# Multiplying modulation weights ahead of the own projections in a hybrid decoder step

### Which function is being tuned?

```python
ada = jax.nn.silu(c) @ w_ada[l] + b_ada[l]
sh_m, sc_m, gt_m, sh_f, sc_f, gt_f = jnp.split(ada[:, None, :], 6, axis=-1)
hm = rms_norm(x, g_mix[l]) * (1.0 + sc_m) + sh_m
proj = hm @ w_in[l]
xr, yg, u, v = jnp.split(proj, [D_RG, 2 * D_RG, 2 * D_RG + D_SG], axis=-1)
xc, new_buf = causal_conv(xr, conv_state[l], conv_w[l], conv_b[l])       # width 4
hr, h_last = rg_lru(xc, lru_state[l], ...)     # two gate products, a scan over all tokens
rg_out = hr * jax.nn.gelu(yg)
sg_out = spatial_gate(u, layer_norm(v, ln_v_g[l], ln_v_b[l]), w_s[l], b_s[l])  # per chunk of 128
merged = jnp.concatenate([rms_norm(rg_out, g_rg[l]), rms_norm(sg_out, g_sg[l])], axis=-1)
x = x + gt_m * (merged @ w_out[l])
hf = rms_norm(x, g_ffn[l]) * (1.0 + sc_f) + sh_f
x = x + gt_f * (jnp.square(jax.nn.relu(hf @ w_ff1[l])) @ w_ff2[l])       # 4096 wide
y = rms_norm(x, g_final)
```

### Which lines change?

The pieces of three modulation vectors (`gt_m`, `sc_f`, `sh_f`) are loaded before those of `yg`, `u` and `out`, in other slots, and their products stand earlier in TensorE's program; the projection of `v` goes before the last gate products, and `yg` and `u` behind them. The scale weights of the first norm come in eight pieces of 512 KB used in five turns, not in four of 1 MB. Ten products of a constant at the start of TensorE's program are left out. ScalarE has small instructions (`table_of`) that need a table ahead of the point where it is wanted. The banks and VectorE's order follow.

```diff
+SCALES = [(0, 1), (1, 1), (2, 2), (4, 2), (6, 2)]
+SCALE_OF = [0, 1, 2, 2, 3, 3, 4, 4]
...
-PLACES = [(("sh_m", 0), 2), (("sh_m", 1), 3), (("yg", 0), 0), (("v", 0), 1), (("u", 0), 2),
-          (("gt_m", 0), 3), (("gt_m", 1), 0), (("sc_f", 0), 1), (("sc_f", 1), 2), (("sh_f", 0), 3), (("sh_f", 1), 0),
-          (("out", 0), 1), (("out", 1), 2), (("ff", 0), 4), (("ff", 1), 5), (("ff", 2), 6), (("ff", 3), 3), (("ff", 4), 0),
-          (("ff", 5), 1), (("ff", 6), 2), (("ff", 7), 4), (("ff", 8), 5), (("gt_f", 0), 6), (("ff", 9), 3),
-          (("ff", 10), 0), (("gt_f", 1), 1), (("ff", 11), 2), (("ff", 12), 4), (("ff", 13), 5), (("ff", 14), 6),
-          (("ff", 15), 3)]
+PLACES = [(("sh_m", 0), 2), (("sh_m", 1), 3), (("gt_m", 0), 0), (("gt_m", 1), 1), (("v", 0), 2), (("sc_f", 0), 3),
+          (("sc_f", 1), 0), (("sh_f", 0), 1), (("sh_f", 1), 3), (("yg", 0), 0), (("u", 0), 1), (("out", 0), 3),
+          (("out", 1), 2), (("ff", 0), 4), (("ff", 1), 0), (("ff", 2), 1), (("ff", 3), 5), (("ff", 4), 6),
+          (("ff", 5), 3), (("ff", 6), 2), (("ff", 7), 4), (("ff", 8), 0), (("gt_f", 0), 1), (("ff", 9), 5),
+          (("ff", 10), 6), (("gt_f", 1), 3), (("ff", 11), 2), (("ff", 12), 4), (("ff", 13), 0), (("ff", 14), 5),
+          (("ff", 15), 6)]
...
-                    when_full(sp, f"strip{2 * slot + 1}")
+                    when_full(sp, f"strip{(2, 4)[slot]}")
...
-            for q in range(4):
-                sp.dma_start(ring[q // 2][:, 2048 * (q % 2):2048 * (q % 2) + 2048].rearrange("p (k n) -> p k n", k=KD),
-                             scales_d[q]).then_inc(scales_in[q], 16)
+            def load_scales(q):
+                k0, n = SCALES[q]
+                for k in range(k0, k0 + n):
+                    sp.dma_start(scale_piece(k), scales_d[k]).then_inc(scales_in[q], 16)
+
+            def load_w(i):
+                q, h = i % 4, i // 4
+                sp.dma_start(w_xr[:, 2 * q:2 * q + 2, 256 * h:256 * h + 256], w_xr_d[h, q]).then_inc(w_xr_in[i], 16)
+
+            load_scales(0)
+            load_x(0)
+            load_w(0)
+            load_scales(1)
+            load_x(1)
+            for q in range(1, 4):
+                load_scales(q + 1)
                 load_x(2 * q)
-                sp.dma_start(w_xr[:, 2 * q:2 * q + 2, 0:256], w_xr_d[0, q]).then_inc(w_xr_in[q], 16)
+                load_w(q)
                 load_x(2 * q + 1)
             load(0)
             load(1)
             for q in range(4):
-                sp.dma_start(w_xr[:, 2 * q:2 * q + 2, 256:512], w_xr_d[1, q]).then_inc(w_xr_in[4 + q], 16)
+                load_w(4 + q)
             sp.dma_start(gates[:], gates_d).then_inc(S["gates_in"], 16)
-            load(2)
-            load(3)
+            for n in range(2, 5):
+                load(n)
             sp.dma_start(wsT[:], ws_d).then_inc(S["ws_in"], 16)
             sp.dma_start(ln[:], ln_d).then_inc(S["ln_in"], 16)
             sp.dma_start(bs[:], bs_d).then_inc(S["bs_in"], 16)
-            load(4)
+            for n in range(5, 13):
+                load(n)
             sp.dma_start(x1[:], x1_d).then_inc(S["x1_in"], 16)
-            for n in range(5, len(ORDER)):
+            for n in range(13, len(ORDER)):
...
-            pe.wait_ge(S["consts_set"], 4)
-            for n in range(10):
-                mm(bank_at(7)[:, 0:P], mean_x[:], mean_x[:], start=True, stop=True)
-
...
+            def inputs(j, *ks):
+                for k in ks:
+                    conv_input(j, k)
+
+            pe.wait_ge(S["consts_set"], 8)
             pe.wait_ge(S["silu_ready"], 1)
-            pe.wait_ge(S["consts_set"], 8)
             scale_strips(0)
             scale_turn(0)
-            for q in range(4):
-                conv_input(0, 2 * q)
-                conv_input(0, 2 * q + 1)
-                if q < 3:
-                    scale_strips(q + 1)
-                    conv_input(1, 2 * q)
-                    scale_turn(q + 1)
-                    conv_input(1, 2 * q + 1)
+            scale_strips(1)
+            inputs(0, 0)
+            scale_turn(1)
+            inputs(1, 0)
+            scale_strips(2)
+            inputs(0, 1)
+            scale_turn(2)
+            inputs(1, 1)
+            inputs(0, 2)
+            scale_strips(3)
+            inputs(0, 3)
+            scale_turn(3)
+            inputs(1, 2)
+            scale_strips(4)
+            inputs(1, 3)
+            scale_turn(4)
+            inputs(0, 4, 5)
+            inputs(1, 4)
             sum_x(0)
             sum_x(1)
-            conv_input(1, 6)
+            inputs(1, 5)
             sum_x(2)
-            conv_input(1, 7)
+            inputs(0, 6, 7)
             vector_half("sh_m", 0)
             vector_half("sh_m", 1)
+            inputs(1, 6, 7)
             shift_strips()
-            conv_input(2, 0)
+            inputs(2, 0)
             shift_turn()
-            for k in range(1, 5):
-                conv_input(2, k)
+            inputs(2, 1, 2)
+            vector_half("gt_m", 0)
             pe.wait_ge(S["gates_in"], 16)
             pe.wait_ge(S["consts_set"], 13)
+            inputs(2, 3)
             gate_product("gr", 0, 0)
-            conv_input(2, 5)
+            vector_half("gt_m", 1)
             gate_product("gi", 1, 0)
-            conv_input(2, 6)
-            conv_input(2, 7)
+            inputs(2, 4, 5)
             gate_product("gr", 0, 1)
-            conv_input(3, 0)
-            conv_input(3, 1)
+            inputs(2, 6)
             gate_product("gi", 1, 1)
-            conv_input(3, 2)
-            conv_input(3, 3)
+            inputs(2, 7)
+            vector_half("sc_f", 0)
+            inputs(3, 0, 1, 2, 3)
             gate_product("gr", 0, 2)
-            conv_input(3, 4)
-            conv_input(3, 5)
+            inputs(3, 4)
             gate_product("gi", 1, 2)
-            conv_input(3, 6)
-            conv_input(3, 7)
+            inputs(3, 5, 6, 7)
+            vector_half("sc_f", 1)
+            project_pair("v", 0)
+            project_pair("v", 1)
+            gate_product("gr", 0, 3)
+            vector_half("sh_f", 0)
+            gate_product("gi", 1, 3)
+            v_by_token("vt", 0, CHUNK)
+            v_by_token("vts", CHUNK, TB)
+            vector_half("sh_f", 1)
             project_pair("yg", 0)
             project_pair("yg", 1)
-            gate_product("gr", 0, 3)
-            project_pair("v", 0)
-            gate_product("gi", 1, 3)
-            project_pair("v", 1)
             project_pair("u", 0)
             project_pair("u", 1)
-            v_by_token("vt", 0, CHUNK)
-            v_by_token("vts", CHUNK, TB)
-            vector_half("gt_m", 0)
-            vector_half("gt_m", 1)
-            vector_half("sc_f", 0)
-            vector_half("sc_f", 1)
             mix_tokens("mixs", 1, TB)
             mix_tokens("mix", 0, CHUNK)
-            vector_half("sh_f", 0)
-            vector_half("sh_f", 1)
             sum_own("ss_sg", sq_own, JB, mean_h, {0: (S["sg_sq"], 1)})
-            sum_own("ss_rg", sq_own[:, JB:KD, :], JB, mean_h, {0: (S["rg_sq"], 1)})
 
             claim(pe, "out")
-            pe.wait_ge(S["merged_sg"], JB)
...
+                if k0 == JB:
+                    sum_own("ss_rg", sq_own[:, JB:KD, :], JB, mean_h, {0: (S["rg_sq"], 1)})
...
+            def table_of(func):
+
+                s.activation(unused[:, tables[0]:tables[0] + 1], eps[:], func)
+                tables[0] += 1
+
+            table_of(ACT.Tanh)
             act.wait_ge(S["cond_in"], 16)
...
+            table_of(ACT.Sqrt)
             for i in range(3):
                 when_full(act, f"ss_x{i}")
                 s.activation(rstd_x[:, XG * i:XG * i + XG], bank_of(f"ss_x{i}")[:, 0:XG], ACT.Sqrt, bias=eps[:]
                              ).then_inc(free_of(f"ss_x{i}"), 1)
+            table_of(ACT.Tanh)
 
...
                 s.activation(ig[:, b, 0:SCAN_W], aa[:, b, 0:SCAN_W], ACT.Square).then_inc(S["act_chain"], 1)
+                table_of(ACT.Sqrt)
...
             decays(0)
-            first_tap(2)
             roots(0)
+            table_of(ACT.Tanh)
             gate_values(1)
             decays(1)
+            first_tap(2)
             roots(1)
+            table_of(ACT.Tanh)
             gate_values(2)
             decays(2)
             first_tap(3)
             roots(2)
-            with_shift(YG, YG, T_YG, ACT.Gelu_apprx_tanh, S["yg_scaled"], S["gelu_done"])
+            table_of(ACT.Tanh)
+            with_shift(vT, vT, T_V, ACT.Identity, S["v_scaled"], S["v_done"])
             gate_values(3)
             decays(3)
-            with_shift(vT, vT, T_V, ACT.Identity, S["v_scaled"], S["v_done"])
             act.wait_ge(S["v_done"], 2 * JB)
             act.dma_start(v_d, vT[:]).then_inc(S["v_stored"], 16)
-            roots(3)
             for i, (r, use) in enumerate(((P, "vt"), (TB, "vts"))):
                 when_full(act, use)
                 s.activation(v_tok[0:r, i, :], bank_of(use)[0:r, :], ACT.Copy).then_inc(free_of(use), 1)
```

(127 more changed lines are left out.)

### What does the profiler show before the change?

How to read it: one execution, slowest core, us unless ns; L and a number is a source line. 1 busy time by engine, 2 the same in 40 slices (tenths; PEclk the granted TensorE clock), 3 DMA queues, 4 the chain that set the end, 5 groups by cost and what they waited for, 6 DMA issues and landing times.

```text
span 341.5 us, 5583 instructions; the slowest of 8 cores (336.0 to 341.5 us)
## 1 busy us (share of the span) xinstructions
PE 289.3 (85%) x2122; PEld 240.6 (70%) x2122; DVE 128.2 (38%) x299; ACT 79.3 (23%) x107; POOL 9.6 (3%) x43
## 2 busy tenths in 40 slices
PE   5699995798809795899537699999999999999992
PEld 4356562465506483797225799999999999899992
DVE  1343349164662639235731414411221111121146
ACT  2434550024555553584100013000000000000001
POOL 2000000020000020000100000000000000000000
PEclk9589999699976999899896899999999999999997
DMA  7999999996000004229999999999999999950001
GB/s 153 309 330 341 336 330 312 336 327 232 0 0 0 2 0 140 107 90 316 293 319 349 328 344 342 338 347 338 350 338 337 343 300 344 335 205 0 3 0 65
DMA packets 12170, 79.23 MB, mean 232 GB/s; under 512 B 1376, under 2 KB 3568, under 8 KB 5616
## 3 DMA queue, kind: packets, MB, share of 16 engines
q1 hardware_dynamic: 11824, 78.51, 69.3%
q10 hardware_dynamic: 288, 0.35, 0.3%
q0 software_dynamic: 32, 0.02, 0.0%
HBM read 78.02 MB, written 0.85 MB: 231 GB/s over the span
## 4 chain that ended last, share of the span: by engine, by line
PE 69%; DVE 11%; DMA 8%; ACT 6%; issue 5%; DVEq 1%; ACTq 0%; SPq 0%
PE psum L595 18%; PE psum L611 17%; PE psum L407 12%; DMA ring<-pieces 6%; PE psum L465 5%; PE psum L574 5%; PE psum L454 3%; PE psum L426 3%; DVE xc L907 3%; DMA ring<-scales 2%; PE psum L494 2%; PE psum L386 1%; DVE row L877 1%; DVE rstd_x L864 1%; PE psum L437 1%
## 5 line engine op out<-in xcount | busy, mean ns | idle before, releaser
L407 PE MATMUL psum<-hm,w_xr_sb 128*128 128x344 f32 x192 | 64.1, 483 | 2.1 <-ACT hm L650 1.8
L595 PE MATMUL psum<-hf,ring 128*128 128x138 f32 x512 | 63.2, 280 | 0.0
L595 PEld LDWEIGHTS psum<-hf,ring 128*128 128x128 f32 x512 | 61.5, 189 | 0.8 <-issue 0.8
L611 PE MATMUL psum<-hidden,ring 128*128 128x136 f32 x512 | 61.8, 279 | 0.0
L611 PEld LDWEIGHTS psum<-hidden,ring 128*128 128x128 f32 x512 | 60.4, 190 | 0.2 <-issue 0.2
L407 PEld LDWEIGHTS psum<-hm,w_xr_sb 128*128 128x128 f32 x192 | 38.0, 203 | 25.8 <-issue 10.8
L1108 DVE TENSOR_TENSOR pre<-psum,rs 128x272 f32<-128x272 f32 x16 | 7.1, 442 | 81.8 <-PE psum L595 81.6
L426 PE MATMUL psum<-ring,silu 128*32 128x256 f32 x320 | 21.7, 425 | 11.7 <-DMA ring<-pieces 11.7
L454 PE MATMUL psum<-xc,gates_sb 128*128 128x346 f32 x48 | 17.5, 504 | 15.7 <-ACTq L691 11.5
L767 ACT ACTIVATE sq_own<-x 128x408 f32<-128x408 f32 (+1 forms) x3 | 1.5, 506 | 120.0 <-DVE x L982 120.0
L465 PEld LDWEIGHTS psum<-hm,ring 128*128 128x128 f32 x192 | 24.6, 200 | 3.1 <-issue 2.7
(11 more groups left out here) (141 smaller groups left out, 212.2 us busy)
## 6 DMA issues: line engine op xcount, KB each, us to landing
ring<-pieces SPq DMA_DIRECT2D x32, 1024.0 KB, 20.1
ring<-pieces SPq DMA_DIRECT2D x15, 2048.0 KB, 20.8
xin<-x SPq DMA_DIRECT2D x8, 516.0 KB, 15.8
ring<-scales SPq DMA_DIRECT2D x4, 1024.0 KB, 14.2
w_xr_sb<-w_xr SPq DMA_DIRECT2D x8, 256.0 KB, 20.4
x<-x SPq DMA_DIRECT2D x1, 544.0 KB, 24.0
y<-y_out SPq DMA_DIRECT2D x2, 272.0 KB, 2.3
gates_sb<-gates SPq DMA_DIRECT2D x1, 512.0 KB, 20.8
```

What stands on the lines that cost most here:

```text
L407: last = mm(bank[:, i, :], w_xr[:, k, P * j:P * j + P], hm[:, k, XG * i:XG * i + XG], start=k == 0, stop=k == KD - 1)
L595: last = mm(bank_at(6 + b % 2)[:, EXT * c:EXT * c + EXT], w[:, k, P * c:P * c + P], hf[:, k, :], start=k == 0 and (b > 0 or c == 0), stop= ...
L611: last = mm(out_tile(o), w[:, c, P * o:P * o + P], hidden[:, b % 2, c, :], start=b == 0 and c == 0 and o % 3 == 0, stop=final and c == 1, ...
```

### How long did it take before?

| | |
|---|---|
| time, median of 2 runs | 341.99 us (341.88 to 342.09) |
| profiled execution: time / span of its slowest core | 343.28 us / 341.5 us |
| spans of the eight cores | 336.0 to 341.5 us |
| TensorE matmul busy | 289.3 us (85%) |
| VectorE busy | 128.2 us (38%) |
| ScalarE busy | 79.3 us (23%) |
| moved by DMA | 79.23 MB, mean 232 GB/s |
| ended the waits of the vector halves (L426) | a weight piece, 11.7 us |

### What was predicted before the run?

Where the change acts, the prediction took a wait for weights, not arithmetic, to hold up the kernel before. Its sum was 342 - 25 - 2 - 1 = 314 us, taken as 315, between 309 and 324 us.

### Faster or slower?

Run time went down by 5.3%.

The changed kernel takes 0.9466 (95% interval 0.9429 to 0.9504) of the time of the kernel before. With 342.73 us for the kernel before beside it, that is about 324.4 us (323.2 to 325.7), so 18 us were gained.

The account below looks back on a forecast made before the run.

Parts of the forecast that it names:

- The stall on the weights goes away: Between last projection and output projection: pieces fetched in the 88 to 100 us DMA hole shrink 33.8 us by about 25.
- The tail behind the last projection: Between last projection and output projection: a chain on VectorE and ScalarE remains, estimated at 9 us.
- Moving the `v` projection ahead: Ahead of the last gate products: fills a gap, paying for two feed-forward shift halves before yg; 2 us gained.
- Early tables, shorter first pieces and no constant products: Early 1.28 us table loads and a halved first scale piece, against no warming products and delayed gate products: 1 us together.
- The feed-forward part stays at TensorE's rate: Feed-forward part: stays bound by TensorE, busy 115.00 of 115.00 us at full clock, with its pieces earlier still.
- The way to the other side, a slower kernel: In-order queue holds yg, u and output weights behind vector halves, TensorE's clock drops: 349 us; slower by over 2%: 0.02.

Follow-up runs that it names:

- the move alone: Only the early loads and products of gt_m, sc_f and sh_f, with the turns and banks they need, put into the kernel before; 0.9916, about 340 us.

### Why was the prediction right in its direction and 9 us too low?

The main cause of the outcome: in the kernel before, two chains led up to the output projection, and the one hid the other. The longer was for weights: seven pieces, five of them of modulation vectors, were issued only as the projections and the first vector halves freed their slots, from 130.6 us on, and TensorE waited for pieces three times, 11.7 us in all, the last time until 181.2 us. The other was VectorE's: `v` was projected late and normalised behind the last scan, by 169.4 us, and the square of the gated values was done at 175.3 us. With the 5.7 us that lay between the sum of squares and the output projection when the weights no longer held it up (180.7 to 186.4 us), this chain alone would have let the output projection begin near 181 us, an estimate, where the weights let it begin at 190.4.

The change removes both, and the kernel gained 18 us (0.9466). With the early loads and products alone, put into the kernel before, the gain was 3 us (0.9916): a wait of 13.0 us for the normalised `v` took the place of the waits for weights, and the moved products, now ahead of the projections, pushed the end of these from 156.6 to 160.3 us and the normalised `v` from 169.4 to 174.0 us. With everything but the early loads and products, nothing was gained (1.0048), as the waits for pieces came back, the longest 6.1 us, and the output projection took 22.1 us, for a reason given below. By themselves the two parts give a gain of 3 us and a loss of 2 us, 1 us together; the other 17 us come only from having both.

The Trainium skill (Perfetto Trace Analysis, Optimization Strategy) advises to look for the gaps on the engine that matters and for the semaphore that blocks each. In the kernel before, that gives the weights. The run with the move alone shows the limit of this reading here: with that gap closed, another of 13.0 us opened at once.

Point by point:

- **The stall on the weights goes away: right.** The output projection began at 166.5 us and not at 190.4, 23.9 us earlier, where I had counted 28 us. The pieces came in the hole as foreseen: between 88 and 100 us the queues moved 206 GB/s where they had moved nothing. The length of the stall was misread, though: 19.89 us is the time of a piece from issue to landing, and TensorE did not stand for it but worked 8.5 of the 20 us from 161 us on. The sum did not use this number; it went by the 33.8 us between the last projection and the output projection.
- **The tail behind the last projection was estimated at 9 us: nearly right.** It measured 10.4 us (156.1 to 166.5 us), of which TensorE waited 4.4 us for the square of the gated values. That it was so short depended on the new order, which normalises `v` ahead of the last scan, and which I had not named as a condition: with the move alone the tail was 26 us (160.3 to 186.4 us).
- **Moving the `v` projection ahead fills a gap and gains 2 us: wrong.** The projections ended at 156.1 us, where they had ended at 156.6. The taps of the last tile were done 7.2 us earlier (126.2 against 133.4 us), but TensorE had more left to do then: five pairs of own projections and not four (3.86 us each at full clock, 5.67 us for the first one in both kernels, at a granted clock of 0.70), and two vector halves of 1.86 us each. The second pair of `v` also waited 2.79 us for a PSUM bank that VectorE freed only after those taps; taking that wait away alone ended the projections just 0.5 us earlier, as VectorE and ScalarE then set the pace.
- **The output projection's own length: a term that was missing from the sum, and the largest one.** I kept it at 16.6 us. The change had put the recurrent group's sum of squares between its two halves, so that the second half waited for that sum, a root, a reciprocal and a merge. It took 21.15 us (166.50 to 187.65 us), of which 3.1 us are this pause; the halves themselves took 10.27 and 7.77 us, 1.4 us more than the whole had. With the sum put back ahead of it the kernel was 4.8 us faster (0.9325), which is half of the 9 us by which the forecast was low. The diff showed this move, and I put its price at nothing.
- **Early tables, shorter first pieces and no constant products were counted together as 1 us: mis-sized inside the total.** Without the early tables the kernel was 4.9 us slower (0.961), so they alone were worth five times that. A load took 1.28 us in every trace. The Trainium skill (ScalarE activation tables: per-element evaluation and per-set limits, What a function is on this engine) puts two functions of different sets one load of 1283 ns apart; by that, the trace agrees. The constant products are worth nothing either way (0.9453 with them).
- **The feed-forward part stays at TensorE's rate: right.** It was busy 100 of 100 us at full clock, and the time from its start to the end was 134.1 us, where it had been 134.5.
- **The way to the other side, a slower kernel**, an in-order queue that only moves the wait, did not happen: no wait for a piece was left between 120 and 200 us. With the move alone the wait was indeed only moved, but to VectorE and not in the queue, and the kernel was still 3 us faster.

The account, by the profiled spans: the sum forecast a gain of 28 us (25 + 2 + 1), and the span fell by 19.7 us. Of the 8.3 us between them 4.1 lie ahead of the output projection (28 less 23.9), 4.5 in it (21.15 less 16.6), and the part behind it gave back 0.4. The timed executions differ by 18.3 us, 1.4 less than the two spans. The range, 309 to 324 us, ended 0.4 us too low, which is less than the noise (323.2 to 325.7 us); the steps named above are off by more than noise.

### What carries over to other kernels?

A long wait in a profile hides the waits that would end just before it. Before its removal is counted, the other inputs of the instructions behind it are to be followed, and the time at which each would be ready written down; here the chain through the normalised `v` stood about 9 us behind the weights in the kernel before (an estimate), and the moved products brought it to 4.0 us (186.4 against 190.4 us), so the two had to be removed together. Every move that a diff makes on the path has its price, small ones too: one sum of squares in the middle of the output projection cost as much as all the table loads that the change hid.

### What was not expected of the hardware?

- A short idle time on TensorE cost more than its own length here: after 4.42 us without work, 8 products of the sum took 2.15 us, and right behind the first half of the output projection (at 176.60 us) as many took 1.09 us. The granted clock was 0.50 during the first of these sums (162.1 to 164.4 us) and still in the first 3.5 us of the output projection, and 1.00 during the second: the levels of 1.2 and 2.4 GHz.
- The ten constant products, 4.60 us long, ran right up to the first strips, which then took 0.96 us and not 1.08; behind a wait of 3.77 us for a piece the next strips took 1.08 us again, at a granted clock of 0.50. From 19.0 us on, at 1.00, twice as many took 1.08 us.
